# Softmax heads worked off between projection blocks, and the output projection started with the softmax rows

## The chip, the cores and the metric

One core of a Trainium2 chip. The metric is the time of one execution on the device in microseconds; the median of three runs of the kernel before is 1644.13 us (1643.48 to 1644.43).

## The reference

One decoder layer over 16 learned meta tokens and 256 tokens of width 2048. RMSNorm, one input projection to 6144+24 columns, then two groups of heads on its parts:

```
u = rmsnorm(h); fq, fk, fv, ff, gq, gk, gv, gr, gz = split(u @ w_in)
o_gla: 4 heads of chunked gated linear attention (chunks of 64, q and k of 128, v of 256),
       decays from log_sigmoid(gz @ w_gate2 + b), output rmsnorm(o) * silu(gr)
o_fox: 8 heads of 128, softmax(q k' + c_q - c_k) v with c = cumsum(log_sigmoid(ff + b)), rmsnorm(o)
h = h + concat(o_gla, o_fox) @ w_out
h = h + mixture of 32 SwiGLU experts (top 1 group of 4, top 2 of its 8), final rmsnorm
```

## The kernel before, in words

Everything is float32. A weight block is split into a rounded part `hi` and a rest `lo`, as the activations are (`uh`, `ul`), and each product of the projections is three matmuls in the rounded form (float32r): L1472 to L1474 for the input projection, L1665 to L1667 for the output projection. The heads' own products are plain float32 matmuls, each of which the trace shows as two instructions.

**The stream.** The weights come in units of 1 MB into six buffers `raw` (SyncE, `load_unit`, L370). ScalarE writes the two `hi` halves of unit c (`hi_unit`, L351; the copy is L359) and VectorE the two `lo` halves (`lo_unit`, L361; L367). There are four halves of each (`SPLIT`), so that both engines can be two units ahead of TensorE: half s of unit c waits until TensorE has used half s of unit c - 2 (`halves_used`). Unit 0 holds the narrow columns (forget gates and `gz`). Units 1 to 48 are the blocks of 128 columns of the input projection, with 16 x 3 matmuls each (`block_unit`, L1463); units 49 to 64 are the output projection, 16 units of 512 rows by 512 columns. `proj_scaled` (L981) takes a block out of its bank into `proj`, when VectorE is two units further on. Each engine's order is written out by hand, in program order, as steps between units.

**The order of the blocks.** First the 24 blocks of the linear heads: Q, K, V and R (`GQ`, `GK`, `GV`, `GR`; the first 6 straight, the rest in a hardware loop `Fori` of three rounds of six), then the 24 of the softmax heads, all Q, all K, all V (`FQ`, `FK`, `FV`). Between the 24 softmax blocks stand the gates (`gate_steps`, in the first seven) and the steps of the four linear heads: `gla_first(h)` (L1499) after the block with i = 7 + 4h, `gla_update(h)` two later, `gla_output(h)` four later, so that the output of a head and the first step of the next stand together.

**The softmax heads.** After the last block the eight heads are worked off in a loop (L1623, L781, L1156), in which no unit is consumed. On TensorE a head is `fox_scores` (scores of 2 x 128 queries against 144 and 272 keys and the bias rows through `sel`, L1587 and L1589, then three transposes of V), one step later `fox_transpose` (five transposes of the probabilities, L1604 to L1607), one more later `fox_values` (L1618, L1620). VectorE masks and reduces (`fox_mask`, L1127), ScalarE takes the exponential and copies V and the probabilities (`fox_exp`, `fox_v`, `fox_pt`).

**The way to the output projection.** One root over the sums of squares of all heads (`root`, L662; L781 and on), the reciprocal, the scaling of the linear heads on VectorE (L1175) and of the softmax heads on GpSimd (L611), then for each of 16 blocks of mixed rows two transposes (L1684), the gate (`gated`, L1179), `mixh` on ScalarE and `mixl` on VectorE. Linear rows are blocks 0 to 7 and softmax rows 8 to 15, in this order. `EARLY_OUT` = 4: the output step of block k stands on TensorE behind the transposes of block k + 4.

## Time and profile before

| what | us |
|---|---|
| median of three runs | 1644.13 |
| the profiled execution | 1645.18 |
| its span | 1643.5 |
| TensorE busy (share of the span) | 1529.0 (93%) |
| VectorE busy | 1150.8 (70%) |
| ScalarE busy | 1017.7 (62%) |
| GpSimd busy | 116.1 (7%) |

A busy time is the sum over an engine's instructions; matmuls are pipelined and their ends are modelled, so that TensorE's share says little of its pace. The page cuts the span into 40 slices of 41 us and gives for each the busy tenths of the engines, the clock that TensorE was granted, in tenths of 2.4 GHz, and the share of the DMA engines.

### The profile page before, as it was taken

What the parts mean: (1) busy time and instruction counts of PE and PEld (TensorE: products, weight loads), DVE (VectorE), ACT (ScalarE), POOL (GpSimd) and SP (SyncE); (2) the same over time, 40 slices, a digit from 0 to 9 for tenths busy, and PEclk for the clock granted to TensorE, in tenths of its full rate; (3) what the DMA queues carried; (4) which work ended last, traced back from release to release, by engine and by line L of the source; (5) the groups of instructions that cost most, each with busy time, mean ns of one, the idle gap of its engine ahead of it and who ended that gap; (6) DMA issues with size and microseconds to landing.
All of it is one profiled execution on the core that took longest, in us unless ns stands there. A gap on an engine that the chain in (4) does not pass through costs nothing.

```text
span 1643.5 us, 23306 instructions
## 1 busy us (share of the span) xinstructions
PE 1529.0 (93%) x7054; PEld 1044.7 (64%) x7054; DVE 1150.8 (70%) x1401; ACT 1017.7 (62%) x1336; POOL 116.1 (7%) x122
## 2 busy tenths in 40 slices
PE   6999999999799579999999999999999999999982
PEld 4999999976588456555555555555555555555550
DVE  4544574442453768878878878888887887888863
ACT  4433553333343368778877877877887787787761
POOL 3000000000200000001000101100010010000010
PEclk9999999985699689999999999999999999999996
DMA  9866655520164249999999999999999999999964
GB/s 215 212 179 177 163 148 153 154 103 0 52 230 154 77 184 371 405 400 396 409 406 392 407 407 393 409 404 400 397 412 404 394 411 406 400 405 406 396 286 155
DMA packets 172793, 487.80 MB, mean 297 GB/s; under 512 B 14081, under 2 KB 112433, under 8 KB 122305
## 3 DMA queue, kind: packets, MB, share of 16 engines
q1 hardware_dynamic: 169120, 478.52, 77.3%
q0 software_dynamic: 3632, 8.76, 1.9%
q8 instruction: 25, 0.41, 0.1%
q14 instruction: 16, 0.12, 0.0%
HBM read 480.94 MB, written 18.87 MB: 304 GB/s over the span
## 4 chain that ended last, share of the span: by engine, by line
PE 81%; DVE 8%; ACT 6%; issue 3%; DMA 1%; SPq 0%; DVEq 0%; ACTq 0%; POOLq 0%
PE bank L1757 14%; PE bank L1735 13%; PE bank L1736 10%; PE bank L1472 6%; PE bank L1474 6%; PE bank L1473 6%; DVE lo L408 5%; PE bank L1747 4%; PE bank L1748 4%; PE bank L1749 4%; ACT yrow L880 3%; PE bank L1775 2%; ACT hi L402 2%; PE bank L1665 2%; PE bank L1667 2%
## 5 line engine op out<-in xcount | busy, mean ns | idle before, releaser
L408 DVE TENSOR_TENSOR lo<-raw,hi 128x1024 fp32r<-128x1024 f32 x636 | 734.7, 1212 | 54.4 <-ACT hi L402 54.3
L402 ACT CAST hi<-raw 128x1024 fp32r<-128x1024 f32 x636 | 625.7, 1049 | 31.6 <-PE bank L1736 27.6
L1735 PE MATMUL bank<-hi,xs 128*128 128x512 f32 x1024 | 437.4, 427 | 29.7 <-DVE lo L408 26.3
L1736 PE MATMUL bank<-lo,xs 128*128 128x512 f32 x1024 | 406.9, 397 | 0.0
L1735 PEld LDWEIGHTS bank<-hi,xs 128*128 128x128 f32 x1024 | 193.6, 189 | 169.2 <-DVE lo L408 129.3
L367 DVE TENSOR_TENSOR lo<-raw,hi 128x1024 fp32r<-128x1024 f32 x134 | 164.0, 1231 | 177.2 <-ACT hi L359 177.1
L359 ACT CAST hi<-raw 128x1024 fp32r<-128x1024 f32 x134 | 139.1, 1047 | 209.3 <-PE bank L1474 173.3
L1472 PE MATMUL bank<-uh,hi 128*128 128x272 f32 (+1 forms) x784 | 227.9, 291 | 5.7 <-DVE lo L367 2.9
L1757 PE MATMUL bank<-raw,hf 128*64 128x512 f32 x512 | 226.6, 595 | 0.0
L1474 PE MATMUL bank<-uh,lo 128*128 128x272 f32 (+1 forms) x784 | 226.4, 289 | 0.0
L1473 PE MATMUL bank<-ul,hi 128*128 128x272 f32 (+1 forms) x784 | 226.2, 289 | 0.0
L1736 PEld LDWEIGHTS bank<-lo,xs 128*128 128x128 f32 x1024 | 194.4, 190 | 32.6
L1757 PEld LDWEIGHTS bank<-raw,hf 128*64 128x64 f32 x512 | 67.5, 137 | 144.3 <-issue 144.3
L1472 PEld LDWEIGHTS bank<-uh,hi 128*128 128x128 f32 x784 | 149.6, 191 | 8.0 <-issue 4.9
L1473 PEld LDWEIGHTS bank<-ul,hi 128*128 128x128 f32 x784 | 149.9, 191 | 0.0
L1474 PEld LDWEIGHTS bank<-uh,lo 128*128 128x128 f32 x784 | 149.7, 191 | 0.0
L852 ACT CAST xs<-xall 128x1024 fp32r (+1 forms) x35 | 34.0, 980 | 144.4 <-PE bank L1749 142.2
L1324 DVE TENSOR_TENSOR xs<-xall,xs 128x1024 fp32r<-128x1024 f32 (+1 forms) x35 | 39.4, 1134 | 105.4 <-ACT xs L852 105.4
L880 ACT COPY yrow<-bank 64x512 f32<-64x512 f32 x128 | 64.9, 585 | 69.2 <-PE bank L1757 69.2
L1747 PE MATMUL bank<-hi,hs 128*64 128x512 f32 x256 | 103.0, 402 | 3.8 <-DVE lo L408 3.8
L1748 PE MATMUL bank<-hi,hs 128*64 128x512 f32 x256 | 101.8, 398 | 0.0
L1749 PE MATMUL bank<-lo,hs 128*64 128x512 f32 x256 | 101.3, 396 | 0.0
(299 smaller groups left out, 1256.0 us busy)
## 6 DMA issues: line engine op xcount, KB each, us to landing
raw<-in_w_exp_gate_dram SPq DMA_DIRECT2D x128, 1024.0 KB, 8.3
raw<-in_w_exp_up_dram SPq DMA_DIRECT2D x128, 1024.0 KB, 6.9
raw<-in_w_exp_down_dram SPq DMA_DIRECT2D x128, 1024.0 KB, 8.3
raw<-in_w_in_dram SPq DMA_DIRECT2D x48, 1024.0 KB, 6.1
raw<-in_w_out_dram SPq DMA_DIRECT2D x16, 1024.0 KB, 5.2
yk<-expert_rows SPq DMA_DIRECT2D x8, 512.0 KB, 7.9
resid<-in_x_dram SPq DMA_DIRECT2D x1, 2048.0 KB, 9.0
resid<-in_x_dram POOLq DMA_DIRECT2D x1, 2048.0 KB, 7.8
```

What stands on the lines that cost most here:

```text
L367: dve.tensor_tensor(lo[g % SPLIT][:, :], raw[slot(c)][:, s * HALF:(s + 1) * HALF], hi[g % SPLIT][:, :].bitcast(F32), ALU.subtract).then_in ...
L402: act.copy(hi[(u.h0 + s) % SPLIT][:, :], raw[u.slot][:, s * HALF:(s + 1) * HALF]).then_inc(hi_ready, 1)
L408: dve.tensor_tensor(lo[(u.h0 + s) % SPLIT][:, :], raw[u.slot][:, s * HALF:(s + 1) * HALF], hi[(u.h0 + s) % SPLIT][:, :].bitcast(F32), ALU. ...
L1472: pe.matmul(out, part(h, kk, P), uh[:, k, a:L], start=(k == 0), stop=False)
L1473: pe.matmul(out, part(h, kk, P), ul[:, k, a:L], start=False, stop=False)
L1474: ins = pe.matmul(out, part(l, kk, P), uh[:, k, a:L], start=False, stop=(k == KD - 1))
L1735: pe.matmul(bank[b][:, :], x, part(hi[g], i % 2, 512), start=(q == 0 and i == 0), stop=False)
L1736: ins = pe.matmul(bank[b][:, :], x, part(lo[g], i % 2, 512), start=False, stop=(q == 3 and i == 3))
L1747: pe.matmul(o, hs[:, q, 0:SLOTS], part(hi[g], i % 2, 512), start=(q == 0), stop=False)
L1748: pe.matmul(o, hs[:, q, SLOTS:2 * SLOTS], part(hi[g], i % 2, 512), start=False, stop=False)
L1749: ins = pe.matmul(o, hs[:, q, 0:SLOTS], part(lo[g], i % 2, 512), start=False, stop=False)
L1757: ins = pe.matmul(bank[2 + i][0:SLOTS, :], hf[:, q - SPLIT_DOWN, :], part(raw[u.slot], i, 512), start=False, stop=(q == 3))
```

## The change

The order of the blocks is turned round. First the 24 softmax blocks come, as Q, K, V of head 0, then of head 1 and so on (`FQ, FK, FV` = 0, 1, 2 of each three), then Q, K, V, R of the linear heads. The hardware loop over the blocks is gone; all are written out. Two tables say after which unit a head's first step stands: `FOX_AT` = 10, 12, 14, 16, 18, 21, 24, 27 and `GLA_AT` = 36, 38, 40, 42; the transposes or the update follow one unit later, the values or the output two. The gates stand in units 4 to 13, one step to a unit. The mean, root and scaling of the softmax rows stand at units 32 and 33 (VectorE alone now scales them), their transposes behind blocks 33 and 34, their split at units 35 and 36. The linear rows get roots of their own at units 43 and 47, their transposes stand behind block 47 and behind the first output unit. The output projection takes the softmax rows first (`mix_block`), and the mixed rows lie in the places of `proj` that are free by then. The 8 R blocks leave the 16 meta columns out (`start_of`), as the Q blocks did and do: 256 columns in place of 272. GpSimd builds `sel` at the start. Behind the output projection the order of the work is as before; some tiles lie elsewhere.

```diff
-    GQ, GK, GV, GR = 0, GH, 2 * GH, 2 * GH + GH * VH
-    FQ = GLA_BLOCKS
-    FK, FV = FQ + FH, FQ + 2 * FH
+    FQ, FK, FV = range(3)
+    GQ = 3 * FH
+    GK, GV, GR = GQ + GH, GQ + 2 * GH, GQ + 2 * GH + GH * VH
...
+        MIX_STEPS = FH // 2 + GH * VH
+        FOX_AT = [max(10 + 2 * h, 3 * h + 6) for h in range(FH)]
+        GLA_AT = [36 + 2 * h for h in range(GH)]
+
+        def head_of(c, heads):
+
+            return heads.index(c) if c in heads else None
+
+        def fox(h, b):
+            return 3 * h + b
 
...
             b = c - U_IN
-            return META if GQ <= b < GQ + GH or FQ <= b < FQ + FH else 0
-
-
...
-
-            h, rest = divmod(i - HEAD0 - later, PER_HEAD)
-            return h if rest == 0 and 0 <= h < GH else None
+            return META if b < 3 * FH and b % 3 == FQ or GQ <= b < GQ + GH or b >= GR else 0
+
+        def out_bank(n, t):
+
+            return bank[2 * ((n + 1) % 2) + t]
+
+        def out_unit(n, j):
+            return U_OUT + n * (D // 512) + j
+
+        def mix_block(i):
+
+            return (i + KD // 2) % KD
+
+        def mix_hi(k):
+            return gla_mix[:, k, 0:SEQ] if k < GH * VH else fox_mix[:, k - GH * VH, FK, 0:SEQ]
+
+        def mix_lo(k):
+            return fox_mix[:, k, FQ, 0:SEQ] if k < GH * VH else fox_mix[:, k - GH * VH, FV, 0:SEQ]
 
         block = ctx.enter_context(nc.Block())
 
...
+            for c in range(U_IN, U_OUT):
+                b = c - U_IN
+                col = b % 3 * FH * HD + b // 3 * P if b < GQ else GLA_COL0 + (b - GQ) * P
+                load_unit(sp, win[:, :, col:col + P], c)
...
+                    row = P * mix_block(4 * j)
+                    load_unit(sp, wout[row:row + 512, n * 512:(n + 1) * 512]
+                              .rearrange("(k p) n -> p k n", p=P), out_unit(n, j))
 
...
-            pool.memset(a2[0][:, :, :], 0.0).then_inc(a2_zero, 1)
-            pool.memset(a2[1][:, :, :], 0.0).then_inc(a2_zero, 1)
-
-            pool.wait_ge(halves_used, halves(U_OUT))
             pool.memset(sel[:, :, :], 1.0).then_inc(heads_consts, 1)
             pool.wait_ge(heads_consts, 1)
             pool.affine_select(out=sel[:, :, :], in_=sel[:, :, :], pattern=[[1, FH], [0, P]],
                                compare_op=ALU.is_equal, fill=0.0, base=0,
                                channel_multiplier=-1).then_inc(heads_consts, 1)
+            pool.memset(a2[0][:, :, :], 0.0).then_inc(a2_zero, 1)
...
-            pool.wait_ge(rms_ready, 1)
-            for h in range(FH):
-                for t in range(TT):
-                    i = TT * (GH + h) + t
-                    o = proj[:, FQ + h, t * P:(t + 1) * P]
-                    pool.tensor_scalar(o, o, rms[:, i:i + 1], None, ALU.mult).then_inc(on_p, 1)
-
-            pool.wait_ge(mixl_ready, KD)
+            pool.wait_ge(mixl_ready, MIX_STEPS)
...
-            for c in range(3, STRAIGHT):
-                hi_unit(act, c)
-            with act.Fori(0, LOOPS) as i:
-                for j in range(RAW):
-                    hi_unit(act, STRAIGHT + j, i)
...
+            for c in range(3, U_OUT + 4):
+                hi_unit(act, c)
+                if c == 5:
+                    fox_gates()
+                if c == 9:
+                    gla_gates()
+                if c == 11:
+                    decays()
+                if c == 12:
+                    decays_last()
+                if c == 13:
+                    decays_middle()
+                if (h := head_of(c - 2, FOX_AT)) is not None:
+                    fox_exp(h)
+                    fox_v(h)
+                if (h := head_of(c - 3, FOX_AT)) is not None:
+                    fox_pt(h)
+                if (h := head_of(c - 4, FOX_AT)) is not None:
+                    fox_sq(h)
+                if c == 32:
+                    root(2, ss[:, g:f], rms[:, g:f])
...
+                if (h := head_of(c - 4, GLA_AT)) is not None:
+                    gla_out(h)
+                if c == 43:
+                    root(3, ss[:, 0:g // 2], rms[:, 0:g // 2])
+                if c == 47:
+                    root(4, ss[:, g // 2:g], rms[:, g // 2:g])
+                    silu_r(range(0, 4))
+                if c == 49:
+                    for k in range(0, 4):
+                        gla_mix_hi(k)
+                if c == 50:
+                    silu_r(range(4, 8))
+                if c == 51:
+                    for k in range(4, 8):
+                        gla_mix_hi(k)
 
             def squares(n):
                 act.wait_ge(resid_ready, n + 1)
...
+            for c in range(4, U_OUT + 4):
+                lo_unit(dve, c)
+                if c - 2 < U_OUT:
+                    proj_scaled(c - 2)
+                if c == 4:
+                    gates_in()
+                if c == 6:
+                    fox_cumulated()
+                if c == 8:
+                    gla_in()
+                if c == 9:
+                    fox_columns()
+                if c == 10:
+                    gla_cumulated()
+                if c == 11:
+                    gla_to_last()
+                if c == 12:
+                    gla_to_middle()
+                if (h := head_of(c - 2, FOX_AT)) is not None:
+                    fox_mask(h)
+                if (h := head_of(c - 3, FOX_AT)) is not None:
...
+                if (h := head_of(c - 4, FOX_AT)) is not None:
+                    fox_out(h)
+                if c == 32:
+                    fox_mean()
+                if c == 33:
+                    fox_normed()
+                if c in (35, 36):
+                    fox_mix_lo(2 * (c - 35))
+                    fox_mix_lo(2 * (c - 35) + 1)
+                if (h := head_of(c, GLA_AT)) is not None:
+                    gla_scaled(h)
+                if (h := head_of(c - 2, GLA_AT)) is not None:
+                    gla_masked(h)
+                    gla_k(h)
+                if (h := head_of(c - 3, GLA_AT)) is not None:
+                    gla_states(h)
+                if c == 43:
+                    gla_mean(range(0, 2))
+                if c == 44:
+                    gla_normed(range(0, 2), 1)
+                if c == 47:
+                    gla_mean(range(2, 4))
+                if c == 48:
+                    gla_normed(range(2, 4), 2)
+                if c in (49, 51):
+                    for k in range(2 * (c - 49), 2 * (c - 49) + 4):
+                        gated(k)
+                if c in (50, 52):
+                    for k in range(2 * (c - 50), 2 * (c - 50) + 4):
+                        gla_mix_lo(k)
 
...
-                block_unit(c, out=bank_of(c)[:, 0:L])
-                if c == 2:
-                    pe.wait_ge(diag_ready, TT + 1)
-                    pe.matmul(bank[6][:, 0:META], ones[0:META, :], diag[0:META, TT, 0:META], start=True, stop=True)
-                    for t in range(TT):
-                        ins = pe.matmul(bank[6][:, META + t * P:META + (t + 1) * P], ones[:, :], diag[:, t, :],
-                                        start=True, stop=True)
-                    ins.then_inc(rstd_mm, 1)
-            with pe.Fori(0, LOOPS) as i:
-                for j in range(RAW):
-                    c = STRAIGHT + j
-                    pe.wait_ge(proj_out, nth(c - U_IN - 1, i))
...
-                pe.wait_ge(proj_out, c - U_IN - 1)
-                block_unit(c, out=bank[c % 2][:, 0:L])
-                if i in gate_steps:
-                    gate_steps[i]()
-                if (h := head_at(i, 2)) is not None:
-                    gla_update(h)
-                if (h := head_at(i, 4)) is not None:
-                    gla_output(h)
-                if (h := head_at(i, 0)) is not None:
-                    gla_first(h)
 
...
+            for c in range(U_IN, U_OUT):
+                if c >= 5:
+                    pe.wait_ge(proj_out, c - U_IN - 1)
+                block_unit(c, bank_of(c)[:, 0:L])
+                if c == 2:
+                    pe.wait_ge(diag_ready, TT + 1)
+                    pe.matmul(bank[6][:, 0:META], ones[0:META, :], diag[0:META, TT, 0:META], start=True, stop=True)
+                    for t in range(TT):
+                        ins = pe.matmul(bank[6][:, META + t * P:META + (t + 1) * P], ones[:, :], diag[:, t, :],
+                                        start=True, stop=True)
+                    ins.then_inc(rstd_mm, 1)
+                if c == 6:
+                    gates()
+                if c == 7:
+                    fox_gates_t()
+                if (h := head_of(c, FOX_AT)) is not None:
+                    fox_scores(h)
+                if (h := head_of(c - 1, FOX_AT)) is not None:
+                    fox_transpose(h)
+                if (h := head_of(c - 2, FOX_AT)) is not None:
+                    fox_values(h)
+                if c in (33, 34):
+                    fox_mix_t(range(4 * (c - 33), 4 * (c - 33) + 4))
+                if (h := head_of(c - 1, GLA_AT)) is not None:
+                    gla_update(h)
+                if (h := head_of(c - 2, GLA_AT)) is not None:
+                    gla_output(h)
+                if (h := head_of(c, GLA_AT)) is not None:
+                    gla_first(h)
+                if c == 47:
+                    gla_mix_t(0)
+                    gla_mix_t(1)
 
             def resid_blocks(n):
                 pe.wait_ge(resid_ready, n + 1)
...
-                    ins = pe.matmul(o, mixh[:, k, cols], part(l, k % 2, 512), start=False, stop=(k == KD - 1))
-                if k % 2 == 1:
...
+                if i % 2 == 1:
...
-                    output_step(0, k - EARLY_OUT)
-
-
             for n in range(D // 512):
+                if n == 1:
+                    pe.wait_ge(proj_out, NB)
...
-                    if n and k == 11:
+                for i in range(KD):
+                    output_step(n, i)
+                    if n == 0 and i == 3:
+                        gla_mix_t(2)
+                        gla_mix_t(3)
+                    if n and i == 11:
                         resid_blocks(n - 1)
```

TensorE, in the middle of the softmax heads, before: the values of one head (`vf`, `pt`), and the scores and V transposes of a later one, in a row.

```order
L1618 MATMUL bank<-vf_112,ptm 128x128 [waits vf_ready,o_fout,pt_d,pt_a]
L1620 MATMUL bank<-vf_112,pt 128x128
L1618 MATMUL bank<-vf_112,ptm 128x128
L1620 MATMUL bank<-vf_112,pt 128x128 x2
L1587 MATMUL bank<-proj 128x144 [waits p_ready]
L1589 MATMUL bank<-ct,sel 128x144
L1587 MATMUL bank<-proj 128x272
L1589 MATMUL bank<-ct,sel 128x272
L1593 MATMUL bank<-ident,proj 16x128 [waits vf_ready]
```

The same steps in the change (L1616 is what L1587 was, L1649 what L1620 was), with the last matmul of block 12 ahead of them and the first of block 13 behind.

```order
L1534 MATMUL bank<-uh,lo_60 128x272
L1616 MATMUL bank<-proj 128x144 [waits proj_out]
L1618 MATMUL bank<-ct,sel 128x144
L1616 MATMUL bank<-proj 128x272
L1618 MATMUL bank<-ct,sel 128x272
L1622 MATMUL bank<-ident,proj 16x128 [waits vf_ready]
L1624 MATMUL bank<-ident,proj 128x128 x2
L1647 MATMUL bank<-vf_90,ptm 128x128 [waits vf_ready,pt_d,pt_a]
L1649 MATMUL bank<-vf_90,pt 128x128
L1647 MATMUL bank<-vf_90,ptm 128x128
L1649 MATMUL bank<-vf_90,pt 128x128 x2
L1532 MATMUL bank<-uh,hi_57 128x256 [waits lo_ready,proj_out]
```

The steps themselves are the same; they now stand between two blocks of 48 matmuls, and the five transposes of the probabilities, which stood behind them, behind the next block.

VectorE at the gates of the linear heads, before: cumulated decays, the differences to the chunk's last one, one unit's `lo` halves, then the scaling of all four heads.

```order
L1047 SCALAR_TENSOR_TENSOR gt_93<-gt_92,gt_91 128x272 [waits dve_step]
L1047 SCALAR_TENSOR_TENSOR gt_93<-gt_92,gt_91 128x272 x3
L1053 TENSOR_TENSOR gt_91<-gt_93 128x4x256 [waits gate_d]
L1056 TENSOR_TENSOR gt_91<-gt_93 128x4x16
L367 TENSOR_TENSOR lo_59<-raw_49,hi_55 128x1024 [waits halves_used,hi_ready]
L367 TENSOR_TENSOR lo_60<-raw_49,hi_56 128x1024 [waits halves_used,hi_ready]
L988 SCALAR_TENSOR_TENSOR proj<-bank,rstd 128x256 [waits halves_used]
L1062 SCALAR_TENSOR_TENSOR gt_94<-proj,gt_94 128x4x256 [waits gate_a,proj_out]
L1065 TENSOR_TENSOR gt_92<-proj,gt_91 128x1088 [waits gate_a,dve_step]
L1066 TENSOR_TENSOR gt_91<-gt_93 128x4x256 [waits dve_step]
L1069 COPY cq<-bank 128x16 [waits fgate_t]
```

The same place in the change, units 10 to 12.

```order
L1062 SCALAR_TENSOR_TENSOR gt_102<-gt_101,gt_100 128x272 x3
L372 TENSOR_TENSOR lo_61<-raw_54,hi_57 128x1024 [waits halves_used,hi_ready]
L372 TENSOR_TENSOR lo_62<-raw_54,hi_58 128x1024 [waits halves_used,hi_ready]
L1011 TENSOR_TENSOR proj<-bank,rstd 128x272 [waits halves_used]
L1070 TENSOR_TENSOR gt_100<-gt_102 128x4x256 [waits gate_d]
L1073 TENSOR_TENSOR gt_100<-gt_102 128x4x16
L372 TENSOR_TENSOR lo_59<-raw_49,hi_55 128x1024 [waits halves_used,hi_ready]
L372 TENSOR_TENSOR lo_60<-raw_49,hi_56 128x1024 [waits halves_used,hi_ready]
L1008 SCALAR_TENSOR_TENSOR proj<-bank,rstd 128x256 [waits halves_used]
L1077 TENSOR_TENSOR gt_101<-gt_102 128x4x256
L1134 COPY_PREDICATED bank<-above,lowest 128x128 [waits scores_f]
```

One gate step stands in each unit, the scaling has gone to units 36, 38, 40 and 42, head by head, and the mask of softmax head 0 (L1134) comes behind unit 12's step.

TensorE at the start of the output projection, before (`mixh`, `mixl` are linear rows here).

```order
L1684 MATMUL bank<-ident,proj 128x128 [waits on_d,mixl_ready]
L1684 MATMUL bank<-ident,proj 128x128
L1665 MATMUL bank<-hi_57,mixh 128x512 [waits mixl_ready,lo_ready]
L1666 MATMUL bank<-hi_57,mixl 128x512
L1667 MATMUL bank<-lo_61,mixh 128x512
L1665 MATMUL bank<-hi_57,mixh 128x512
L1666 MATMUL bank<-hi_57,mixl 128x512
L1667 MATMUL bank<-lo_61,mixh 128x512
L1684 MATMUL bank<-ident,proj 128x128 [waits on_d,mixl_ready]
```

The end of the first output unit in the change (`fox_mix` holds softmax rows): four output steps stand without a transpose between them, and two linear heads' transposes follow.

```order
L1740 MATMUL bank<-hi_58,fox_mix 128x512
L1741 MATMUL bank<-hi_58,fox_mix 128x512
L1742 MATMUL bank<-lo_62,fox_mix 128x512
L1670 MATMUL bank<-ident,proj 128x128 [waits on_d]
L1670 MATMUL bank<-ident,proj 128x128 x3
L1670 MATMUL bank<-ident,proj 128x128 [waits on_d]
L1670 MATMUL bank<-ident,proj 128x128 x3
L1740 MATMUL bank<-hi_55,fox_mix 128x512 [waits mixl_ready,lo_ready]
L1741 MATMUL bank<-hi_55,fox_mix 128x512
L1742 MATMUL bank<-lo_59,fox_mix 128x512
```

Of the transposes of mixed rows the 16 of the softmax heads and 8 of the linear ones have gone ahead of the stage, and 8 stand in it in one place.

## Rows read from the trace of the kernel before

**Rows 1.** Page, the granted clock of TensorE in 40 slices of 41 us.
```profile
PEclk9999999985699689999999999999999999999996
```
**Rows 2.** Busy time by stage; the first line names the columns.
```profile
core 0: us, PE busy (x) PEld busy (x) DVE busy (x) ACT busy (x) POOL busy (x), PEclk, DMA share, GB/s
28.40:353.80 325.40, 322.41 (x2500) 311.69 (x2500) 170.29 (x216) 136.40 (x152) 2.60 (x4) 0.99 0.64 171
353.80:436.00 82.20, 71.56 (x218) 46.53 (x219) 28.46 (x98) 25.68 (x97) 5.08 (x8) 0.52 0.11 39
355.40:427.60 72.20, 69.29 (x208) 44.66 (x208) 21.54 (x78) 21.06 (x84) 0.76 (x1) 0.51 0.13 44
436.00:536.30 100.30, 100.30 (x467) 81.63 (x465) 46.53 (x56) 41.51 (x60) 7.46 (x20) 0.98 0.45 158
536.30:585.80 49.50, 26.16 (x113) 23.84 (x112) 34.22 (x94) 20.55 (x41) 1.45 (x2) 0.72 0.19 64
585.80:1643.50 1057.70, 995.06 (x3712) 573.33 (x3712) 860.45 (x921) 782.53 (x968) 85.42 (x64) 0.98 0.95 383
```
**Rows 3.** Timeline: start, duration (us); softmax head 0 at 355, a later one at 372.
```profile
355.48 0.48 PE L1587 MATMUL bank<-proj 128*128 128x144 f32 x2 [1.74 <-ACT junk L731]
356.98 0.95 PE L1589 MATMUL bank<-ct,sel 8*128 8x272 f32 x2
360.06 0.38 ACT L753 ACTIVATE pr<-bank,rs 128x144 f32<-128x144 f32 x1 [4.68 <-DVE rs L1135]
372.72 0.69 PE L1587 MATMUL bank<-proj 128*128 128x144 f32 x2
375.32 1.27 PE L1589 MATMUL bank<-ct,sel 8*128 8x272 f32 x2
381.51 0.45 PE L1587 MATMUL bank<-proj 128*128 128x144 f32 x1
```
**Rows 4.** Timeline, TensorE: a linear head's output, the next one's first step, a block.
```profile
321.57 0.59 PE L1541 MATMUL bank<-vn,a 128*128 128x256 f32 x2
324.43 0.27 PE L1511 MATMUL bank<-ident,gt 128*16 128x128 f32 x1
324.54 0.38 PE L1513 MATMUL bank<-ident,gt 128*128 128x128 f32 x2
325.33 0.37 PE L1472 MATMUL bank<-uh,hi 128*128 128x272 f32 x1
```
**Rows 5.** Busy time by stage, around that place (columns of rows 2).
```profile
321.00:329.00 8.00, 8.00 (x60) 6.51 (x60) 2.80 (x7) 3.61 (x10) 0.00 (x0) 1.00 0.60 224
```
**Rows 6.** Timeline, TensorE: matmuls of 272 columns, then of 256, inside blocks.
```profile
326.18 0.29 PE L1472 MATMUL bank<-uh,hi 128*128 128x272 f32 x1
332.18 0.28 PE L1472 MATMUL bank<-uh,hi 128*128 128x272 f32 x1
225.74 0.28 PE L1472 MATMUL bank<-uh,hi 128*128 128x256 f32 x1
228.23 0.28 PE L1472 MATMUL bank<-uh,hi 128*128 128x256 f32 x1
```
**Rows 7.** The gates' stall: the matmul behind it, its 16 us; then 40 us in the hardware loop.
```profile
214.80 0.58 PE L1472 MATMUL bank<-uh,hi 128*128 128x256 f32 x1 [2.86 <-DVE proj L988]
208.00:224.00 16.00, 13.14 (x89) 12.94 (x88) 15.79 (x21) 9.05 (x10) 0.00 (x0) 0.79 0.36 92
80.00:120.00 40.00, 40.00 (x321) 40.00 (x320) 19.31 (x21) 13.61 (x13) 0.00 (x0) 1.00 0.65 170
```
**Rows 8.** Timeline, TensorE: first transposes of mixed rows, first output matmul.
```profile
432.39 1.97 PE L1684 MATMUL bank<-ident,proj 128*128 128x128 f32 x8 [5.01 <-DVE proj L1175]
436.04 0.77 PE L1665 MATMUL bank<-hi,mixh 128*128 128x512 f32 x1
```
**Rows 9.** Page, costliest groups: busy us, mean ns, idle before, releaser.
```profile
L367 DVE TENSOR_TENSOR lo<-raw,hi 128x1024 fp32r<-128x1024 f32 x134 | 164.0, 1231 | 177.2 <-ACT hi L359 177.1
L359 ACT CAST hi<-raw 128x1024 fp32r<-128x1024 f32 x134 | 139.1, 1047 | 209.3 <-PE bank L1474 173.3
```

More of the change, by code:

```diff
@@ L146, in hybrid_layer @@
         assert early.at <= keep_resid_end
+        vf = [fox_pv(f"vf{i}", [P, 1 + TT, HD]) for i in range(2)]
+        pt = fox_pv("pt", [P, 3, P])
+        assert fox_pv.at <= early.at
         proj_area = Area(keep.at)
         proj = proj_area("proj", [P, NB, L])
+        fox_mix = Area(keep.at)("fox_mix", [P, FH, 3, L], F32R)
+        gla_mix = Area(keep.at + 4 * GQ * L)("gla_mix", [P, GH * VH, L], F32R)
+        head = Area(keep.at + 4 * GR * L)
+        sel = head("sel", [FH, FH, P])
+        pr = head("pr", [P, TT, L])
+        ptm = head("ptm", [META, TT, P])
+        lowest = head("lowest", [P, P])
+        assert head.at <= proj_area.at and GK + GH == GQ + GH * VH == GV and GH * VH == FH
         temp = Area(proj_area.at)
@@ L994, in _ @@
             proj_scaled(1)
-            for c in range(4, STRAIGHT):
-                lo_unit(dve, c)
-                proj_scaled(c - 2)
-            with dve.Fori(0, LOOPS) as i:
-                for j in range(RAW):
-                    lo_unit(dve, STRAIGHT + j, i)
-                    proj_scaled(STRAIGHT + j - 2, i)
+            own(dve.memset(lowest[:, :], LOWEST))
             def gates_in():
@@ new lines, in fox_mix_lo, with gla_mean @@
+            def fox_mix_lo(j):
+                dve.wait_ge(mixh_ready, j + 1)
+                dve.scalar_tensor_tensor(out=fox_mix[:, 2 * j:2 * j + 2, FV, 0:SEQ],
+                                         in0=bank[4 + j][:, :].rearrange("p (h l) -> p h l", h=2), scalar=fgain[:, 0:1],
+                                         in1=fox_mix[:, 2 * j:2 * j + 2, FK, 0:SEQ].bitcast(F32), op0=ALU.mult,
+                                         op1=ALU.subtract).then_inc(mixl_ready, 1)
+            def gla_mean(heads):
+                dve.wait_ge(o_gout, heads.stop)
+                mean_eps(ss[:, TT * heads.start:TT * heads.stop], ss[:, TT * heads.start:TT * heads.stop], DV)
@@ new lines, in gla_mix_t @@
+            def gla_mix_t(h):
+                if h == 0:
+                    pe.wait_ge(k_ready, GH)
+                    pe.wait_ge(v_ready, GH)
+                    pe.wait_ge(st_ready, GH)
+                    pe.wait_ge(o_gout, GH)
+                pe.wait_ge(on_d, TT * (h + 1))
+                o = proj[:, GV + VH * h:GV + VH * (h + 1), :].rearrange("p a l -> p (a l)")
+                for i in range(VH):
+                    for t in range(TT):
+                        ins = pe.transpose(bank[4 + h][:, (i * TT + t) * P:(i * TT + t + 1) * P],
+                                           o[:, t * DV + i * P:t * DV + (i + 1) * P], ident[:, :])
+                ins.then_inc(mix_t, 1)
```

344 lines of the change are left out of this document (132 added, 212 removed).

## The prediction

> **What bounds the kernel now.** I read the stages first, then inside each the engine that waits last. The profiled execution took 1645.2 us, 1.6 over its span and 1.05 over the median of 1644.1; the sum below is made against the 1645.2. A measurement of this kernel tells about 0.2% (3.3 us) from no change.
>
> The stages [rows 2] are: input projection, 28.4 to 353.8 (325.4 us), TensorE busy for 322.4 at a clock of 0.99; then 82.2 us until the first output matmul, at a clock of 0.52 and with DMA at 0.11; the output projection, 100.3 us; norm and routing, 49.5; the experts, 1057.7, with the DMA engines at 0.95. The page shows the hole as the slices of clock 8, 5, 6 [rows 1]. The experts are bound by their loads. These can't run ahead of the layer by more than the six buffers, so time won before 536.3 should come off the end one for one.
>
> In the projection TensorE is the bound: a block of 48 matmuls of 272 columns takes 6.00 us [rows 6], in which VectorE needs 2 x 1.23 us for `lo` and about 0.4 to empty the bank, and ScalarE 2 x 1.05 for `hi` [rows 9]. In the softmax heads it is TensorE too, but at half clock: a head comes every 381.51 - 372.72 = 8.79 us [rows 3], TensorE is busy for 69.3 of 72.2 us, and VectorE and ScalarE for 21.5 and 21.1, 2.7 each per head [rows 2]. The clock was still full in the first head: its first three products began 1.50 us before the fourth (355.48 to 356.98), in a later head 2.60 (372.72 to 375.32) [rows 3]. So the heads' work is not long in itself; it stands where the granted clock is 1.2 GHz and no weights flow.
>
> **The change, part by part.**
>
> 1. *The stage of the heads goes.* 353.8 to 436.0: 82.2 us off. In it are the eight heads, their mean and root, the scaling, the wait of the first transposes for it (5.01 us) and the first split [rows 8].
>
> 2. *The heads come back between blocks.* Nothing in the trace has softmax heads between blocks; the nearest is a linear head's output with the next one's first step. It holds float32 products and transposes for 3.76 us, 321.57 to 325.33 [rows 4], and the clock around it is 1.00 [rows 5]. The longest new piece, scores of one head and values of another, is of the same kind and about 3.8 us. So I take full clock. Price of a head: half of 8.79 is 4.4; by the ratio of rows 3, 1.50 to 2.60, it is 5.1. The scores are the part that gave 0.58; transposes, 0.11 us apart at full clock [rows 4], and products of 128 columns fill much of the rest and should go nearer to half. I take 4.6, ends 4.4 and 5.1: 8 x 4.6 = 36.8. The steps stand at 20 places (24 less four shared). Coming back to a block costs little, its first matmul lasting 0.37 us where others have 0.29 [rows 4, 6]; I take 0.15 a place, ends 0 and 0.3: 3.0.
>
>    The trace shows transposes 0.11 us apart though each is 0.27 long [rows 4]. The Trainium skill, page "TensorE: Matmul & The Clock Gate", section "Part 4: PE-mode transpose", gives some 275 ns for one in a kernel's context. Taken as the price of each in a row, the 64 transposes of the heads and 24 of mixed rows would add 88 x 0.165 = 14.5 us and give an estimate of 1608. The rows decide, since start to start is what the engine pays.
>
> 3. *Mixed rows.* 16 softmax transposes behind blocks 33 and 34, 8 linear ones behind 47: 24 x 0.11 + 3 x 0.15 = 3.1. Their roots, scaling and splits run on ScalarE and VectorE beside blocks. If that cover is gone, the root and scaling cost at most what stood before the first transposes, 5.01.
>
> 4. *R blocks.* 8 go from 272 to 256 columns. 21 matmuls of 256 took 2.49 us (225.74 to 228.23), 0.1186 each against 0.125: 48 x 8 x 0.0064 = 2.5 off [rows 6].
>
> 5. *The gates.* Before, VectorE and ScalarE wait for each other in units that they share with splitting; VectorE is busy for 15.8 of 16 us there, TensorE waits 2.86 us and then runs slowly, the clock 0.79 over the 16 us [rows 7]. That is 6.7 us at half clock, of which 0.8 fall on the wait; half of 5.9 is 2.9. Together 5.8. With one step to a unit no engine's unit comes to much over 6.7 us once, and two units of lead absorb that. I take it all as won; end 0.
>
> 6. *The loop written out* costs and gives nothing: in the loop TensorE was busy for 40.00 of 40.00 us, 321 matmuls [rows 7]. DMA: the same 64 MB, now over about 460 us in place of 508 with a hole; no stage of the projection had it above 0.64 [rows 2]. `sel` on GpSimd has nothing queued ahead that is late.
>
> 7. *Output projection, 100.3.* Eleven of its pairs of transposes stood between output steps: 11 x (0.22 + 0.02) = 2.6 off. It began at half clock (0.98 over the stage [rows 2]): 1.5 off. One group of 8 transposes comes in: 1.0. So 97.2. The linear rows must be split while the first two output units (softmax rows, 24 matmuls each) run; VectorE has 2.5 + 4 x 0.5 us for a unit of some 5.5. It fits, with no room for a second delay.
>
> Sum: input projection 325.4 + 36.8 + 3.0 + 3.1 - 2.5 - 5.8 = 360.0; output 97.2; together 457.2 where 507.9 stood. 50.7 us less: 1594.5, beside the median 1593.5. The ends of heads and places (-1.6, +4.0; -3.0, +3.0) and of the gates (+5.8) give 1588 to 1606.
>
> **Can the other engines keep up?** Densest, a head comes each two blocks: VectorE 2.9 + 1.4 us a block, ScalarE 2.1 + 1.3, TensorE 6.0 + 2.3. By load, easily. By latency: from the end of block c, `hi`, `lo` and the bank take 2.7 us, since they stand ahead of the mask on VectorE; the mask and maxima take 2.1 (product until 357.9, exponential at 360.06 [rows 3]); the exponential about 1. That makes 5.8, and TensorE asks for it after 2.3 + 6.0 = 8.3. What is queued behind a late mask is the `lo` of the next unit, and TensorE waits for that: it has two to three us to give.
>
> **Rivals.**
>
> *A. The queues get late.* Mask, exponential and splitting share two queues in a fixed order. For it: the gates' stall is just this. Against it: the slack above, and no wait of TensorE for a split at the linear heads. One such event costs what the gates' did, 5.8 us. Two to four give 1605 to 1617; at each head, 1640.
>
> *B. The clock falls at the long places.* For it: in the heads' stage the clock fell and did not come back over 72 us of float32 work on a busy TensorE [rows 2]. Against it: rows 5. A fall costs half of the rest of the piece and some 6 us of block at half pace, 2 + 3 plus what a second piece loses; at the four shared places it makes about 26 us: 1620.
>
> *C. The clock falls at every place: slower.* Heads then cost 8.79 again (+33.4) and the blocks behind them 20 x 3.0: 93 us, 1687. It turns the change into a loss from 11 of the 20 places on, at 4.7 us each. In the stage of the gates the clock fell after a wait of 2.86 us, and the new pieces have no wait in them; so it is unlikely.
>
> *D. The change doesn't move what it says.* In the new order, as instructions, the heads' products do stand between blocks on TensorE; what could still be lost is only that the 50 us come back as a wait in the norm and routing, where the instructions are the same. I give it nothing of its own.
>
> **How the numbers follow.** The sum as it stands: 0.62. A: 0.19, nearly all of it at two to four events. B: 0.12. C: 0.04, and with it all that is slower. Something more won than I count, from heads at 4.4 and a faster output stage: 0.03. The range holds the likeliest case, its low end with the ends of the costs (1588, and 4 for what I don't see), A up to four events and the nearer part of B: 1584 to 1620. Faster by over 0.2%: 0.94; within 0.2%: 0.02 (A at each head); slower: 0.04.
>
> **What would show it.** No stage without weights; the softmax heads' products between blocks from unit 10 on; the granted clock 0.99 or 1.00 from 40 us to the output projection's end; a head's instructions some 4.6 us in all; a block of R 5.7 us; no wait of TensorE around the gates; the first output matmul at about 388 us and the last at about 486; norm, routing and experts as long as before (49.5 and 1057.7). It is wrong if slices of the projection show a clock below 0.9, if TensorE waits for `lo` or for `pr` behind unit 10, or if the stages behind the output projection grow.

## The result and the profile after

The changed kernel takes 1592.9 us (median of 4 runs, 1591.75 to 1594.23) where the kernel before took 1644.2 on the same chip (4 runs, 1643.48 to 1644.43): a ratio of 0.9689, 95% interval 0.9672 to 0.9706, 51.3 us less. Its profiled execution took 1592.7 us, 1.7 over its span of 1591.0. The prediction said 1593.5, 50.7 less.

The page's row of the granted clock has no hole any more where rows 1 had 8, 5, 6; the 6 that is left is the norm and routing:

```profile
PEclk9999999999996999999999999999999999999996
```

Busy time by stage, with the same bounds as in rows 2: input projection, output projection, norm and routing, experts. There is no stage of heads.

```profile
core 0: us, PE busy (x) PEld busy (x) DVE busy (x) ACT busy (x) POOL busy (x), PEclk, DMA share, GB/s
28.40:386.90 358.50, 358.48 (x2732) 335.57 (x2733) 199.28 (x332) 161.83 (x255) 3.53 (x5) 1.00 0.59 161
386.90:483.30 96.40, 96.40 (x453) 79.29 (x451) 44.21 (x50) 39.62 (x52) 1.44 (x10) 1.00 0.51 176
483.30:533.90 50.60, 25.79 (x114) 24.06 (x113) 34.32 (x94) 21.86 (x42) 1.46 (x2) 0.73 0.17 62
533.90:1591.00 1057.10, 994.84 (x3712) 573.82 (x3712) 860.00 (x921) 782.35 (x968) 73.51 (x64) 0.98 0.95 383
```

The reader should see that TensorE is busy for 358.48 of 358.50 us at a clock of 1.00, with the heads in it, and that both projections together take 454.9 us where 507.9 stood: 53.0 less. The stages behind them answer to 49.5 and 1057.7 before, so 0.5 us of the 53.0 is lost there. The bounds are these rows of the timeline (start, duration): the first output matmul, VectorE's first piece of residual behind the last one, the first expert matmul.

```profile
386.90 0.39 PE L1740 MATMUL bank<-hi,fox_mix 128*128 128x512 f32 x1
...
483.29 1.29 DVE L1268 TENSOR_TENSOR resid<-bank,resid 128x512 f32<-128x512 f32 x2 [11.52 <-PE bank L1742]
...
533.89 0.50 PE L1796 MATMUL bank<-hi,xs 128*128 128x512 f32 x1 [3.40 <-DVE xs L1384]
```

Between the first block and the end of the output projection, the view of the waits has for TensorE one wait alone, ahead of the first block, as before:

```profile
PE bank L1532 <- DVE lo L372: 2.9, 1, 2.9
```

One head now, in TensorE's timeline. Head 0's scores (L1616, L1618) and its value transposes (L1622, L1624) stand behind unit 10, its probabilities' transposes (L1633 to L1636) one block later, and its value products (L1647, L1649) a block after that, behind the scores of head 1. L1532 is where a block begins.

```profile
99.19 0.41 PE L1616 MATMUL bank<-proj 128*128 128x144 f32 x2
99.52 0.51 PE L1618 MATMUL bank<-ct,sel 8*128 8x144 f32 x2
...
101.52 0.37 PE L1532 MATMUL bank<-uh,hi 128*128 128x272 f32 x1
101.73 0.29 PE L1533 MATMUL bank<-ul,hi 128*128 128x272 f32 x1
...
107.61 0.38 PE L1633 MATMUL bank<-ident,pr 128*16 128x128 f32 x2
107.83 0.27 PE L1634 MATMUL bank<-ident,pr 128*128 128x128 f32 x1
107.94 0.27 PE L1635 MATMUL bank<-ident,pr 128*128 128x128 f32 x1
108.05 0.27 PE L1636 MATMUL bank<-ident,pr 128*128 128x128 f32 x1
108.07 0.37 PE L1532 MATMUL bank<-uh,hi 128*128 128x272 f32 x1
...
114.17 0.41 PE L1616 MATMUL bank<-proj 128*128 128x144 f32 x2
...
116.68 0.48 PE L1647 MATMUL bank<-vf,ptm 16*128 16x128 f32 x2
...
118.39 0.37 PE L1532 MATMUL bank<-uh,hi 128*128 128x256 f32 x1
```

From start to start the parts are 101.52 - 99.19 = 2.33, 108.07 - 107.61 = 0.46 and 118.39 - 116.68 = 1.71 us: a head is 4.50 us, where rows 3 had 8.79. A block's first matmul takes 0.21 us to the next (101.52 to 101.73) where inside a block it is 0.125: 0.09 a place. The long piece, 114.17 to 118.39, is 4.22 us, 0.18 more than its two parts are elsewhere: the value transposes come to 0.31 us there, where ahead of a block they are 0.14 (101.38 to 101.52). With the 20 places and the four long pieces the heads come to 8 x 4.50 + 20 x 0.09 + 4 x 0.18 = 38.5 us.

How near rival A was shows on the other two engines, for the same head 0:

```profile
103.07 0.29 DVE L1134 COPY_PREDICATED bank<-above,lowest 128x128 f32<-128x128 uint32 x1
...
105.68 0.20 ACT L741 ACTIVATION_READ_ACCUMULATOR pr<-bank,rs 128x1 f32 x1
```

The mask begins at 103.07, behind the `lo`, the emptying of a bank and a step of the gates, and the last of the exponentials is done at 105.88. TensorE asks for it at 107.61. So 1.7 us were left at this place, which holds a gates' step as well; at the other seven heads the same two times are 2.5 to 4.8 us apart.

### The profile page after: what moved, and what is told of

It reads as the page before. It is cut to its first block, busy times and chain, and to the rows that moved or that the text cites. A ratio compares the mean times of both kernels' runs of the same rounds, so it can differ in the third digit from the quotient of the medians.

```text
span 1591.0 us, 23016 instructions
## 1 busy us (share of the span) xinstructions
PE 1489.1 (94%) x7054; PEld 1020.4 (64%) x7054; DVE 1148.8 (72%) x1414; ACT 1016.8 (64%) x1336; POOL 94.0 (6%) x106
## 4 chain that ended last, share of the span: by engine, by line
PE 82%; DVE 8%; ACT 5%; issue 3%; DMA 1%; DVEq 0%; SPq 0%; ACTq 0%; POOLq 0%
PE bank L1818 14%; PE bank L1796 14%; PE bank L1797 11%; PE bank L1532 6%; PE bank L1534 6%; PE bank L1533 6%; DVE lo L413 5%; PE bank L1808 4%; PE bank L1809 4%; PE bank L1810 4%; ACT yrow L901 3%; PE bank L1836 2%; ACT hi L407 2%; PE bank L1742 2%; PE bank L1740 2%
## 5 line engine op out<-in xcount | busy, mean ns | idle before, releaser
L1532 PE MATMUL bank<-uh,hi 128*128 128x272 f32 (+1 forms) x784 | 227.8, 291 | 2.9 <-DVE lo L372 2.9
L1532 PEld LDWEIGHTS bank<-uh,hi 128*128 128x128 f32 x784 | 148.6, 190 | 5.3 <-issue 5.3
```

The lines of the kernel that those rows point to most:

```text
L1532: pe.matmul(out, part(h, kk, P), uh[:, k, a:L], start=(k == 0), stop=False)
```

## The experiments

All times are medians; a ratio is to the kernel before on the same chip, with its 95% interval. The kernel before gave 1645.0 us beside group8, group2, dense and r272, 1644.3 beside linfirst and b_gates, and 1642.2 beside group1, long2 and long3. Unless it says otherwise, an edit is made to the changed kernel.

**group8: all heads in one piece, behind block 28.** The steps of the heads are called from a table of groups, in each engine's program; the head in front runs one step ahead of the next, as in the heads' stage of the kernel before.

```diff
-        FOX_AT = [max(10 + 2 * h, 3 * h + 6) for h in range(FH)]
+        FOX_AT = []
+        FOX_GROUPS = {28: (0, 1, 2, 3, 4, 5, 6, 7)}
+
+        def in_groups(c, *steps):
+            hs = FOX_GROUPS.get(c, ())
+            for s in range(len(hs) + 2 if hs else 0):
+                for later, step in enumerate(steps):
+                    if 0 <= s - later < len(hs):
+                        for one in step:
+                            one(hs[s - later])
...
+                in_groups(c, (fox_scores,), (fox_transpose,), (fox_values,))
```

> The changed kernel with all eight softmax heads worked off in one piece behind block 28, in the pipelined order of the kernel before, with no block between them; all else as in the change. Theory (the heads were slow because a long piece of their work runs at half clock): the piece lasts about 72 us as in rows 2 where the 20 places of the change hold some 38, and a block at half clock follows, so 1593 + 34 + 3 = about 1630, with a granted clock near 0.5 over the piece. Rival (what counted was only that the tail, mean, root and scaling, was hidden, and the heads cost the same anywhere): 1593 plus 3 to 5 us of waits at the two ends, at most 1600.

1626.7 us (1626.49 to 1628.22), ratio 0.9896 (0.9871 to 0.9921): 33.8 over the change. The timeline and two windows show why:

```profile
205.48 0.41 PE L1627 MATMUL bank<-proj 128*128 128x144 f32 x2
...
211.62 0.28 PE L1633 MATMUL bank<-ident,proj 128*16 128x128 f32 x1 [1.58 <-ACT vf L759]
...
276.17 0.57 PE L1543 MATMUL bank<-uh,hi 128*128 128x272 f32 x1
212.00:282.00 70.00, 67.39 (x220) 46.31 (x218) 18.85 (x68) 21.12 (x83) 0.00 (x0) 0.51 0.02 6
282.00:290.00 8.00, 8.00 (x66) 8.00 (x65) 4.03 (x4) 2.45 (x3) 0.00 (x0) 1.00 0.28 70
```

The heads' bunch has the clock and the waits of the old stage, 70 us at 0.51 with TensorE busy for 67.4, and the clock is back when blocks come. From its first score product to the first matmul of the block behind it the bunch is 276.17 - 205.48 = 70.7 us, where the heads take 38.5 in the change. The block behind it begins at half clock too, for 4.0 us (276.17 to 280.16), which costs another 1.8. That makes 34.0, against 33.8 between the medians (35.4 between the two profiled spans). Three waits of TensorE inside the bunch (1.6, 1.2 and 1.4) are 4.2 of it, the other 30 are half clock. So what the places between blocks buy is for the most part the clock. What group8 still has on the kernel before, 18.3 us, are the other items of the sum: 10.0 of the old stage around the heads (82.2 - 72.2), less 2.6 for mixed rows, 5.8 of gates, 2.3 of R blocks and 3.9 of output, 19.4.

**group2: four pieces of two heads.**

```diff
+        FOX_GROUPS = {13: (0, 1), 18: (2, 3), 23: (4, 5), 28: (6, 7)}
```

> The same with four pieces of two heads each, behind blocks 13, 18, 23 and 28. Each piece holds about 9.5 us of float32 work at full clock plus 2 us of waits for mask, exponential and copies. If the clock falls inside each piece: half of it and the block behind at half clock, about 7 us a piece, 1620. If it does not fall in pieces of this length: 4 x 2 us of waits, 1601.

1635.9 us (1635.3 to 1638.41), ratio 0.9955 (0.9939 to 0.9972). Neither number that I had given, 1601 or 1620, was near. The first piece:

```profile
123.47 0.38 PE L1633 MATMUL bank<-ident,proj 128*16 128x128 f32 x1 [1.57 <-ACT vf L759]
127.40 0.59 PE L1644 MATMUL bank<-ident,pr 128*16 128x128 f32 x2 [2.05 <-ACT pt L765]
133.32 0.76 PE L1658 MATMUL bank<-vf,ptm 16*128 16x128 f32 x2 [1.38 <-DVE proj L1161]
122.00:136.30 14.30, 9.40 (x33) 6.86 (x34) 3.11 (x11) 4.49 (x18) 0.00 (x0) 0.52 0.23 63
```

Three waits make 5.0 us a piece where I had assumed 2: for copies of the values and probabilities by ScalarE and for the first head's output by VectorE, with no third head's work to run meanwhile. 4 x 5.0 is 20 of the 43 us over the change; the rest is put down to the clock, 0.52 from the first wait to the piece's end, and still low at the start of the block behind it.

**group1: each head by itself, with no block between its steps.**

```diff
+        FOX_GROUPS = {10: (0,), 12: (1,), 14: (2,), 16: (3,), 18: (4,), 21: (5,), 24: (6,), 27: (7,)}
```

> Each softmax head stands by itself in one piece (behind blocks 10, 12, 14, 16, 18, 21, 24 and 27): its score products, transposes and value products follow each other with no block between, everything else as in the changed kernel. By the theory that the gain is cover and clock together, a piece has its own mask, exponential and copies exposed: the pieces of two heads lost some 5 us in waits each, so here 8 x 4.5 = 36 us on the changed kernel's 1593 if the clock holds (1629), and 7 to 8 us a piece if it falls behind the waits (near 1650, no better than the kernel before). By the rival that the pieces of two lost because they were long (10 us and more) and not because of their waits, these pieces of 4.6 us of work keep the clock at 1.00: 1629 or less.

1653.4 us (1652.77 to 1655.86), ratio 1.0059 (1.004 to 1.0077): 0.6% slower than the kernel before, with heads still between blocks. Waits by releaser (total, times, longest), the window up to 385 us, and the first piece behind its long wait:

```profile
PE bank L1644 <- ACT pr L750: 25.5, 8, 4.2
PE bank L1658 <- ACT pt L765: 4.5, 8, 0.6
28.40:385.00 356.60, 326.26 (x2247) 302.83 (x2248) 166.90 (x272) 136.02 (x210) 2.78 (x4) 0.89 0.50 131
106.15 0.59 PE L1644 MATMUL bank<-ident,pr 128*16 128x128 f32 x2 [4.17 <-ACT pr L750]
106.54 0.42 PE L1645 MATMUL bank<-ident,pr 128*128 128x128 f32 x1
106.75 0.42 PE L1646 MATMUL bank<-ident,pr 128*128 128x128 f32 x1
111.00 0.57 PE L1543 MATMUL bank<-uh,hi 128*128 128x272 f32 x1
115.22 0.38 PE L1543 MATMUL bank<-uh,hi 128*128 128x272 f32 x1
```

30.0 us of waits, and transposes 0.21 us apart behind them: the clock fell (0.77 to 0.91 over each 40 us from 80 to 320) and at the first place came back some 4 us into the next block. The rival had it held at 1.00 in such short pieces, and fell. Span against span, 1652.7 - 1591.0 = 61.7 us are 30.0 of waits and 31.7 of half clock, about 4 a place. The stagger of one and two units is therefore worth both: it covers the mask and exponential, and it keeps the clock.

**dense: three heads' steps at one place.** The reverse of the last: more float32 work at a place, and none that waits.

```diff
-        FOX_AT = [max(10 + 2 * h, 3 * h + 6) for h in range(FH)]
+        FOX_AT = list(range(20, 28))
```

> The changed kernel with a head started behind each of the blocks 20 to 27, so that scores, transposes and values of three heads stand together: six pieces of about 4.8 us of float32 work at 10 places in place of 20. Theory (full clock holds, entering a place costs about 0.1 us): 1592, within 1.5 us of the change. Rival clock: a fall in each of the six long pieces costs about 5 us each, 1620. Rival queues: VectorE has 2.9 + 2.7 us for each such block and is late; at 5.8 us for a stall like the gates', one to eight of them, 1599 to 1639.

1593.4 us (1591.56 to 1593.69), ratio 0.9694 (0.9674 to 0.9715): as the change. A full piece runs from the first row to the second, 4.76 us, and in the 90 us from 160, in which all full pieces lie, the clock is 1.00 and TensorE never idle:

```profile
196.53 0.41 PE L1616 MATMUL bank<-proj 128*128 128x144 f32 x2
...
201.29 0.36 PE L1532 MATMUL bank<-uh,hi 128*128 128x256 f32 x1
160.00:250.00 90.00, 90.00 (x640) 78.42 (x639) 46.20 (x107) 38.47 (x102) 0.00 (x0) 1.00 0.40 106
```

**long2 and long3: dense with each head's score products made two and three times.** The repeated products write the same result again.

```diff
-                for t in range(TT):
+                for t in 2 * list(range(TT)):
```

> The kernel `dense` (three heads' steps at each of ten places) with every score product made twice (the same result written again; only work is added): pieces of some 6.9 us of float32 work with no wait in them. If the clock falls behind waits and not within work that has none, it stays at 1.00 and the time is dense's 1593.4 + 8 x 2.1 = 1610. If the length of float32 work alone lowers it, the windows of the pieces show less than 1.00, and the time is over 1615.

> As long2, with every score product made three times: pieces of some 9.0 us. Clock at 1.00 throughout: 1593.4 + 8 x 4.2 = 1627. If float32 work of this length lowers the clock, the end of the piece and the block behind it run at half speed: 5 us or more at each of the eight long places, 1665 or more.

long2 took 1624.8 us (1618.53 to 1626.95), ratio 0.9878 (0.9836 to 0.9919); long3 1658.0 (1655.99 to 1661.19), ratio 1.0092 (1.0056 to 1.0127). TensorE has in both no wait inside the projection, and yet the clock falls. In long2, the first piece (158.04 to 163.21) with the block behind it, then the third (185.69 to 192.65):

```profile
160.12 0.51 PE L1616 MATMUL bank<-proj 128*128 128x144 f32 x2
160.00:165.00 5.00, 5.00 (x20) 3.54 (x20) 2.56 (x8) 0.26 (x1) 0.00 (x0) 0.68 0.62 171
165.00:170.00 5.00, 5.00 (x29) 5.00 (x29) 0.00 (x0) 2.21 (x7) 0.00 (x0) 0.64 0.17 42
...
185.00:190.00 5.00, 5.00 (x25) 2.99 (x24) 1.97 (x3) 1.04 (x1) 0.00 (x0) 1.00 0.08 16
190.00:195.00 5.00, 5.00 (x38) 4.43 (x38) 2.77 (x10) 2.76 (x11) 0.00 (x0) 1.00 0.75 199
```

In long3 a piece of 9.1 us kept the clock, 189.80 to 198.94, where that before it and that behind it lost it:

```profile
180.00:185.00 5.00, 5.00 (x23) 4.00 (x24) 1.99 (x7) 1.33 (x6) 0.00 (x0) 0.69 0.63 176
190.00:195.00 5.00, 5.00 (x21) 2.71 (x19) 1.56 (x2) 1.04 (x1) 0.00 (x0) 1.00 0.21 46
195.00:200.00 5.00, 5.00 (x31) 3.71 (x31) 2.35 (x9) 1.64 (x7) 0.00 (x0) 1.00 0.59 166
210.00:215.00 5.00, 5.00 (x15) 2.82 (x14) 1.49 (x5) 0.00 (x0) 0.00 (x0) 0.50 0.60 165
```

So the theory that only a wait lowers the clock is wrong: float32 work without a wait does it too, but not in every piece. Of the 31.4 us that long2 has over dense, 17 are work, worked out at full clock, and the other 14 are put down to the clock. I don't know what tells the pieces apart that fall. The length of a piece alone doesn't: the first of long2 fell and one of 9.1 us held. That first piece is short, too. It has the score products twice, 2.08 us each at full clock (158.04 to 160.12), and the value transposes, 0.25: some 4.4 us of work, less than the 4.76 of dense's full pieces, all of which kept the clock. It differs from them in what it holds, score products for the most part; that this is the cause is not shown.

**linfirst: the output projection takes the linear rows first again.** All their transposes stand ahead of it, and the gating and splits of the last four of their eight blocks a unit or two earlier.

```diff
         def mix_block(i):
 
-            return (i + KD // 2) % KD
+            return i
...
+                if c == 48:
+                    gla_mix_t(2)
+                    gla_mix_t(3)
```

> The changed kernel with the output projection taking the linear rows first and the softmax rows last, as before the change; all four linear heads' transposes stand ahead of it, and their gating and splits in one piece at units 49 and 50. Theory (the softmax rows first are what hides the linear rows' splits): TensorE waits once, for the split of the first linear row, which VectorE reaches about 3.3 us after block 48, and runs some us at half clock if the clock falls on that: 3.3 to 6.5 us more, 1596 to 1599.5. Rival (the splits were early enough in either order): no change. Other rival (they queue ahead of the next unit's lo half, so that TensorE waits again): 10 us or more.

1596.2 us (1595.82 to 1602.27), ratio 0.9718 (0.9702 to 0.9735): 3.3 over the change, and the intervals of the two ratios just overlap. The trace has one wait that the change hasn't got:

```profile
391.27 0.47 PE L1746 MATMUL bank<-hi,gla_mix 128*128 128x512 f32 x1 [2.28 <-DVE fox_mix L1205]
391.00:395.00 4.00, 3.73 (x16) 3.09 (x17) 4.00 (x12) 3.07 (x6) 0.00 (x0) 1.00 0.80 260
```

TensorE waits 2.28 us for the split of the rows that were last to be made; with the softmax rows in front that split has two output units as cover. The clock stayed at 1.00 behind this wait.

**r272: the R blocks with 272 columns again.**

```diff
-            return META if b < 3 * FH and b % 3 == FQ or GQ <= b < GQ + GH or b >= GR else 0
+            return META if b < 3 * FH and b % 3 == FQ or GQ <= b < GQ + GH else 0
```

> The changed kernel with the R blocks of 272 columns again (the 16 meta columns computed, as before). Theory (a block is bound by the columns that stream through TensorE): 8 x 48 x 0.0064 = 2.5 us more, 1595.4. Rival (a block is bound by loading 128 columns of weights 48 times, or by the splitting): no change.

1595.9 us (1593.76 to 1597.75), ratio 0.9708 (0.9686 to 0.973). The interval overlaps that of the change; the trace tells more, with the first output matmul at 389.24 where it was 386.90: 2.3 us for these columns.

**b_gates: the kernel before, with its gates spread over more units.** The linear heads' steps start two units later and stand three apart, as the gates' last steps ask.

```diff
-        HEAD0, PER_HEAD = 7, 4
+        HEAD0, PER_HEAD = 9, 3
...
-            gate_steps = {1: fox_gates, 2: silu_r, 4: gla_gates, 5: decays, 6: decays_middle}
+            gate_steps = {1: fox_gates, 2: silu_r, 4: gla_gates, 6: decays, 7: decays_last, 8: decays_middle}
```

> The kernel before with only its gate steps spread: cumulated decays, differences, the scaling of all heads and the middle decays each in a unit of its own (steps 5, 6, 7, 8), and the linear heads from step 9 on at every third block to make room. Theory (the stall is two queues waiting for each other in shared units): the wait of 2.86 us and the half clock behind it go, 5.8 us less than before, 1638.4. Rival (the work itself is too much: 4.9 us of scaling in one unit still makes VectorE late): the stall moves and the time stays at 1644.

1643.5 us (1642.5 to 1644.17), ratio 0.9996 (0.9987 to 1.0005): no gain. The blocks, then the heads' stage, and the wait ahead of it:

```profile
28.82:348.40 319.58, 319.55 (x2500) 308.85 (x2500) 167.90 (x215) 136.20 (x155) 0.57 (x2) 1.00 0.65 174
352.22:425.00 72.78, 70.17 (x206) 45.10 (x207) 21.36 (x77) 21.06 (x84) 0.76 (x1) 0.50 0.12 44
352.22 0.82 PE L1591 MATMUL bank<-proj 128*128 128x144 f32 x2 [3.85 <-DVE proj L993]
```

The blocks take 319.6 us where rows 2 had 325.4, the full 5.8, and the wait of rows 7 is gone. The first transposes of mixed rows come at 430.67 against 432.39 [rows 8], so 1.7 of 5.8 are left there, and two things took the rest. The first comes with this edit and not with the gates. In the kernel before the output of the last linear head stood behind the last block:

```profile
351.35 0.59 PE L1541 MATMUL bank<-vn,a 128*128 128x256 f32 x2
```

It ran to 353.7 and covered 2.4 us of the time in which VectorE splits and empties the last bank. With the linear heads three apart it stands earlier (it begins at 339.78), and nothing covers that time: TensorE waits 3.85 us, for VectorE, where it waited 1.74 [rows 3]. The heads begin 4.0 us behind the last block (348.2 to 352.22), as they did before, 4.1 (351.35 to 355.48), so that 3.3 us of the gain reach them. The second is the clock. The first head finds it low, its first row lasting 0.82 us for 0.48, and from the start of the heads to those transposes it takes 78.45 us for 76.91, 1.5 more. The first expert matmul comes at 584.93 against 585.81, so 0.9 is left; where the last 0.8 went I have not found. A run that spreads the gates and keeps the linear output behind the last block was not made, so what the gates alone are worth in the kernel before stays open.

## Why the prediction held

**The bound.** That TensorE at half clock was what the heads' stage cost, and not dependence or the other engines, is shown by group8: the same heads in a bunch cost 33.8 us more, of which waits are 4.2. That time won ahead of the experts comes off the end holds within 0.5 us, with the experts at 1057.1 for 1057.7 and the norm and routing at 50.6 for 49.5.

**The heads (item 2).** Taken at 4.6 us and 0.15 a place, 39.8; measured 4.50 and 0.09, and 0.18 more at each of the four shared places, 36.0 + 1.8 + 0.7 = 38.5. The longest new piece is 4.2 us where the prediction had about 3.8. The full clock, taken from rows 4 and 5, held at every place. My reason for it was that the new pieces are like a linear head's piece, of about its length, and have no wait in them. The full clock came as forecast, but the reason is weaker than it reads: group1 lost the clock in short pieces that wait, and long2 in a piece of some 4.4 us of work that does not. Why the pieces of the change are on the safe side is not shown.

**The transposes.** The probabilities' transposes are 0.11 us apart, each 0.27 long, as rows 4 had it. The Trainium skill, page "TensorE: Matmul & The Clock Gate", section "Part 4: PE-mode transpose", has some 275 ns for one, and says that the full clock does not engage for them. The first agrees as a duration; as to their pace this kernel shows otherwise than the second, 0.11 us apart where the clock is 1.00 and 0.21 in group1, where it had fallen. Whether transposes by themselves would keep the clock up no run here shows. The estimate of 1608 by the page was 15 us too high.

**Gates (item 5).** The 5.8 us are there in b_gates to the tenth, as to the place. As a gain at the end it rests on the sum below, which closes with it, and not on b_gates, whose own spacing and low clock took most of it back. Gates put together again inside the changed kernel were not tried.

**R blocks (item 4)** 2.5 predicted, 2.3 measured. **Mixed rows (item 3)** 3.1 predicted; in the trace eight transposes are 0.79 us (273.66 to 274.45) and the return to the block 0.09, three times: 2.6. **The sum of the projection**: 325.4 + 38.5 + 2.6 - 2.3 - 5.8 = 358.4 by measured terms, 358.5 on the trace, 360.0 predicted. The loop written out (item 6) leaves no more than the 0.1 between. **The output projection (item 7)**: 96.4 for 97.2; its room was real but small, since linfirst waits where there are not two units of cover.

**Rivals.** A did not come about, by 1.7 us at the tightest place. I had written two to three to give; from the end of the block to the exponentials it took 105.88 - 99.19 = 6.7 us, not 5.8, because a step of the gates stood ahead of the mask. B and C did not come about here, and their mechanism is real. I had B at a fall costing 2 + 3 us and C at 4.7 a place: group1 lost 4 us of clock a place, at eight places, and with its waits came out slower than the kernel before, as C would. Against C I had written that the new pieces have no wait in them; by long2 that alone doesn't keep the clock, so the argument was incomplete, and it does not explain why C stayed away.

**The remainder.** The prediction's projection was 1.5 us too long, its output 0.8 too long, and the stages behind it 0.5 too short: together the 1.8 between the 1594.5 of the sum and the 1592.7 of the profiled execution. Norm and routing grew by 1.1 us. The routing's matmuls wait 2.70 us for ScalarE's `u2t` where they waited 1.82 before; why was not looked into. The low end of the range was added up wrongly by 0.9: the ends of heads and places take 4.6 off 1593.5, which is 1588.9 and not 1588; nothing hangs on it.

## What to carry to other kernels

When a stage runs at half clock with its engine nearly always busy, making it shorter is one way. Spreading it over neighbours that run at full clock is another: here 34 of the 51 us, for a reordering. Stagger the steps of one item by whole blocks, so that no piece waits, and keep each piece short; group1 has the same work between the same blocks and loses everything by leaving the stagger out. Then read the granted clock at each piece, since short and free of waits was not enough in long2. Follow a gain to the end of the program: of the 5.8 us that b_gates won among the blocks 0.9 reached the experts, because its new spacing uncovered a wait and the clock was low behind it.

## What the runs showed of the hardware

- The granted clock fell to 1.2 GHz within work that had no wait at all (long2, from about 162 us, 4 us into its first piece, which holds some 4.4 us of work), stayed at 2.4 GHz through a like piece of 9.1 us (long3, from 189.80), and through every piece of 4.8 us in dense. A wait of 2.28 us did not lower it in linfirst; one of 2.86 was followed by a low clock in rows 7.
- In the stage of the heads it did not come back, at 0.50 over 72.8 us in b_gates with TensorE busy for 70.2 of them. Among blocks it was back 3.1 us in (136.34 to 139.43 in group2), 4.2 (111.00 to 115.22 in group1) or 5.9 (214.80 to 220.72 in the kernel before). The Trainium skill, page "TensorE: Matmul & The Clock Gate", section "Part 1: The HAM clock gate", has activity release the clock: the blocks of these traces agree, the stage of b_gates does not.
- What decides between two pieces of like length stays open.
